# Small TensorE products issued side by side, and one output unit in three fp32r passes

## The diff under test

Time steps (two targets of 32 partitions), forget gates and decay (8 rows at partition 0, and 16 rows, now at partition 32), and router logits (two token halves, now in two banks) are issued block by block with both targets in turn. The linear attention's scores and the SSD's direct products run the heads in the inner loop, so that neighbouring matmuls use different halves of the rows, or of the columns. The second unit of the neighbourhood attention's output is made of three fp32r passes, with the splits of its two weight slots and of its input on ScalarE and VectorE.

```diff
...
 
-SPLIT_TOO = ("ssd_out", "na_in", "ple_0", "ple_1")
-SPLIT_UNITS = STAGE_UNITS | dict(ffn2_0=15, ffn2_1=15)
+SPLIT_TOO = ("ssd_out", "na_in", "na_out", "ple_0", "ple_1")
+SPLIT_UNITS = STAGE_UNITS | dict(ffn2_0=15, ffn2_1=15, na_out=1)
 
...
     silu_g = sb("silu_g", [P, SETS, 2 * T])
-    gla_w2 = sb("gla_w2", [16, T])
+    gla_w2 = sb("gla_w2", [48, T])
     ramp = sb("ramp", [P, T])
...
 
+    na_out_high = lambda s: high_area(KD * s, KD)
+    heads_hi, heads_lo = act_r[:, 8:16, :], high_area(32, 8)
+
     def ple_high(c, s):
...
     def parts_before(stage):
-        return EVEN_H + KD * [s for s in SPLIT if s != "ssd_out"].index(stage)
+        return EVEN_H + KD * [s for s in SPLIT if s not in ("ssd_out", "na_out")].index(stage)
 
...
                   sp.dma_start(dst, src).then_inc(cols_in, 16)
-                sp.dma_start(gla_w2[:, :], A["e_gla_w2"][0]).then_inc(cols_in, 16)
+                sp.dma_start(gla_w2[32:48, :], A["e_gla_w2"][0]).then_inc(cols_in, 16)
                 sp.dma_start(d_rows[:, P:P + 2], A["ssd_d_2"].rearrange("a (j g) -> j (a g)", g=2)).then_inc(cols_in, 16)
...
                 banks_free(u)
-                for s, n in ((0, 8), (1, 16)):
+                for s in range(2):
                     pe.wait_ge(slot_full[2 * u.r + s], u.full())
-                    for k in range(KD):
-                        if s == 0:
-                            ready(k)
-                        i = mm(banks[2 * u.r + s][0:n, 0:T], slot(u, s, KD)[:, k, 0:n], h(k), start=(k == 0), stop=(k == KD - 1))
+                for k in range(KD):
+                    ready(k)
+                    for s, rows in enumerate((slice(0, 8), slice(32, 48))):
+                        i = mm(banks[2 * u.r + s][rows, 0:T], slot(u, s, KD)[:, k, 0:rows.stop - rows.start], h(k),
+                               start=(k == 0), stop=(k == KD - 1))
                 i.then_inc(unit_done, 1)
...
                 for j in range(2):
-                    i = mm(bank_x[:, j * T:(j + 1) * T], gla_w2[:, j * P:(j + 1) * P], soft[0:16, 2, :], start=True, stop=True)
+                    i = mm(bank_x[:, j * T:(j + 1) * T], gla_w2[32:48, j * P:(j + 1) * P], soft[32:48, 2, :], start=True, stop=True)
                 i.then_inc(decay_ps, 1)
...
                     kd = gla_kd[:, 2 * (i % 3):2 * (i % 3) + 2, :]
-                    for hd in range(4):
-                        part = slice(DH * (hd % 2), DH * (hd % 2) + DH)
-                        q = gla_qd[part, hd // 2, i * GB:(i + 1) * GB]
-                        for s in range(2 if i >= NB // 2 else 1):
+                    for s in range(2 if i >= NB // 2 else 1):
+                        for hd in range(4):
+                            part = slice(DH * (hd % 2), DH * (hd % 2) + DH)
+                            q = gla_qd[part, hd // 2, i * GB:(i + 1) * GB]
                             col = i * GB if s == 0 else T + i * GB - P
...
                 pe.wait_ge(cols_in, 16 * (len(COL_LOADS) + 3))
-                for a in range(2):
-                    for k in range(KD):
-                        if a == 0:
-                            ready(k)
-                        i = mm(bank_x[:, a * 8:(a + 1) * 8], hT[:, k, a * P:(a + 1) * P], router[:, k, :],
-                               start=(k == 0), stop=(k == KD - 1))
+                for k in range(KD):
+                    ready(k)
+                    for a, bank in enumerate((bank_x, bank_sum)):
+                        i = mm(bank[:, 0:8], hT[:, k, a * P:(a + 1) * P], router[:, k, :], start=(k == 0), stop=(k == KD - 1))
                 i.then_inc(logit_ready, 1)
...
                     pe.wait_ge(slot_full[2 * u.r + s], u.full())
-                    for k in range(KD):
-                        if s == 0:
-                            ready(k)
+                for k in range(KD):
+                    ready(k)
+                    for s in range(2):
                         i = mm(dt_bank[NH * s:NH * (s + 1), 0:T], slot(u, s, KD)[:, k, 0:NH], h(k),
...
                             pe.wait_ge(pair_read, 2 * g)
-                    for j in range(2):
-                        hd = 2 * n + j
-                        o = pair_bank[64 * j:64 * j + 64, n * T:(n + 1) * T]
-                        f, b = (ssd_seg[g % 2][d][:, hd * 3 * P:(hd + 1) * 3 * P] for d in range(2))
-                        xf, xb = (ssd_x[g % 2][d][:, :, hd * 64:(hd + 1) * 64] for d in range(2))
-                        mm(o[:, 0:T], xf[:, 0, :], f[:, 0:T], start=True, stop=False)
-                        mm(o[:, P:T], xf[:, 1, :], f[:, T:3 * P], start=False, stop=False)
-                        mm(o[:, 0:P], xb[:, 0, :], b[:, 0:P], start=False, stop=False)
-                        i = mm(o[:, 0:T], xb[:, 1, :], b[:, P:3 * P], start=False, stop=True)
+                    for term, (d, s, out, cols) in enumerate(((0, 0, slice(0, T), slice(0, T)), (0, 1, slice(P, T), slice(T, 3 * P)),
+                                                              (1, 0, slice(0, P), slice(0, P)), (1, 1, slice(0, T), slice(P, 3 * P)))):
+                        for j in range(2):
+                            hd = 2 * n + j
+                            decay = ssd_seg[g % 2][d][:, hd * 3 * P:(hd + 1) * 3 * P]
+                            i = mm(pair_bank[64 * j:64 * j + 64, n * T:(n + 1) * T][:, out], ssd_x[g % 2][d][:, s, hd * 64:(hd + 1) * 64],
+                                   decay[:, cols], start=(term == 0), stop=(term == 3))
                     i.then_inc(pair_ready, 1)
...
 
+            def last_heads_product(u):
+
+                banks_free(u)
+                pe.wait_ge(y_low, 17)
+                for s in range(2):
+                    pe.wait_ge(w_low, slots_before("na_out", 0) + (s + 1))
+                    high, low = na_out_high(s), slot(u, s, KD, rounded=True)
+                    for t in range(2):
+                        cols = slice(t * P, (t + 1) * P)
+                        w_hi, w_lo = lambda k: high[:, k, cols], lambda k: low[:, k, cols]
+                        x_hi, x_lo = lambda k: heads_hi[:, k, :], lambda k: heads_lo[:, k, :]
+                        ins = three_passes(banks[2 * u.r + s][:, t * T:(t + 1) * T], ((w_hi, x_hi), (w_lo, x_hi), (w_hi, x_lo)), KD)
+                ins.then_inc(unit_done, 1)
+
             def out_product(stage, ready):
                 for i in range(2):
+                    if stage == "na_out" and i == 1:
+                        last_heads_product(Unit(base[stage] + i))
+                        continue
                     wide(Unit(base[stage] + i), KD, lambda k: act[:, k, :], ready if i == 0 else None)
...
                 tally.up(activation(gate_in[0:8, 2, :], banks[2 * u.r][0:8, 0:T], ACT.Identity, bias=small[0:8, FB_COL:FB_COL + 1]))
-                activation(soft[0:16, 2, :], banks[2 * u.r + 1][0:16, 0:T], ACT.Copy).then_inc(evac, 1)
+                activation(soft[32:48, 2, :], banks[2 * u.r + 1][32:48, 0:T], ACT.Copy).then_inc(evac, 1)
                 tally.wait(se)
...
 
+            def na_out():
+
+                u = Unit(base["na_out"] + 1)
+                for s in range(2):
+                    high_part(u, s, KD, na_out_high(s))
+                se.wait_ge(heads_read, n_fox // 2 + 8)
+                activation(heads_hi, act[:, 0:8, :], ACT.Copy).then_inc(y_normed, 1)
+
             def ple(stage):
...
                     na()
+                if stage == "na_out":
+                    na_out()
                 if stage == "even_ffn":
...
                 rt = lambda r, c=slice(0, 8): route[:, r:r + 2, c]
-                tally.up(vec.tensor_copy(rt(LOGIT), bank_x[:, 0:16].rearrange("p (a e) -> p a e", a=2)))
+                for a, bank in enumerate((bank_x, bank_sum)):
+                    tally.up(vec.tensor_copy(route[:, LOGIT + a, 0:8], bank[:, 0:8]))
                 tally.up(vec.memset(route[:, GATE:POS + 2, :], 0.0))
...
             def out_product(stage, gate):
+                if stage == "na_out":
+                    for s in range(2):
+                        low_part(Unit(base[stage] + 1), s, KD, na_out_high(s), slots_before(stage, 0))
+                    ve.wait_ge(y_normed, 17)
+                    nc.vector.tensor_tensor(heads_lo, act[:, 0:8, :], as_f(heads_hi), ALU.subtract).then_inc(y_low, 1)
                 for i in range(2):
...
```

## What the kernel has to compute

```python
# even mixer: forget gates (8 columns) and low-rank decay (16 columns) of the input projection
proj = h @ e_w_in                       # ... 3*512 + 8 + 2*256 + 2*512 + 16 columns
logf = log_sigmoid(proj[forget] + e_fox_fb)          # 8 heads
log_a = log_sigmoid(proj[rank16] @ e_gla_w2 + e_gla_b2) / 16
# linear attention: S_t = diag(a_t) S_{t-1} + k_t^T v_t ; o_t = q_t S_t       (4 heads, dk 64)
# mixture of experts
logits = h @ o_router                   # 1024 x 8
# SSD, forwards and backwards, 32 heads of 64
dt = softplus(dt_raw.reshape(b, s, 2, 32) + dt_bias)
scores = cb[..., None] * exp(seg)       # decays times C.B
y_diag = einsum('bcqkgj,bckgjp->bcqgjp', scores, x * dt)
# neighbourhood attention
h = h + o.reshape(b, s, 1024) @ na_w_out             # two units of 512 output columns
```

## Where the time went without the edit

| | |
|---|---|
| time, median of 3 runs | 2883.92 us (2883.28 to 2886.87) |
| profiled execution's own time | 2878.7 us |
| its span | 2877.0 us |
| TensorE matmul busy | 2782.3 us (97%) |
| TensorE weight load busy | 2421.2 us (84%) |
| VectorE busy | 1945.6 us (68%) |
| ScalarE busy | 1400.9 us (49%) |
| GpSimd busy | 277.7 us (10%) |
| share of TensorE in the chain that ended last | 86% |
| mean granted TensorE clock | 0.983 |
| DMA | 609.75 MB, mean 212 GB/s |

### Profiler output for the unedited kernel

The page is one execution under the profiler, slowest core; times in us unless marked ns, Lnnn a source line. Parts: engine busy times, 40 slices in busy tenths (PEclk is TensorE's granted clock), DMA queues, the critical chain, the costliest instruction groups (busy, mean ns, idle before and its releaser), DMA issues.

```text
span 2877.0 us, 39422 instructions
## 1 busy us (share of the span) xinstructions
PE 2782.3 (97%) x15554; PEld 2421.2 (84%) x15555; DVE 1945.6 (68%) x2301; ACT 1400.9 (49%) x1569; POOL 277.7 (10%) x251
## 2 busy tenths in 40 slices
PE   6999999999999999999999999999999999999999
PEld 5879988887888888888878888888888988996888
DVE  5466552548888888887455773785577577585775
ACT  2233323227777776775444541343555455445544
POOL 0015732300000000000001000011100010010000
PEclk9989999989999999999999999999999999999999
DMA  8836674268999999997563654433356456481553
GB/s 266 272 127 209 213 237 117 69 232 311 332 345 372 334 343 345 367 339 282 183 212 120 200 167 147 132 124 109 127 187 208 143 176 210 156 214 64 194 179 114
DMA packets 504832, 609.75 MB, mean 212 GB/s; under 512 B 50201, under 2 KB 371836, under 8 KB 504700
## 3 DMA queue, kind: packets, MB, share of 16 engines
q1 hardware_dynamic: 502224, 606.82, 63.1%
q10 hardware_dynamic: 2476, 1.06, 0.1%
HBM read 605.75 MB, written 1.05 MB: 211 GB/s over the span
## 4 chain that ended last, share of the span: by engine, by line
PE 86%; DVE 5%; DMA 3%; issue 3%; ACT 2%; POOL 1%; SPq 0%; DVEq 0%; ACTq 0%; POOLq 0%
PE bank L1485 15%; PE bank L1489 8%; PE bank L2138 7%; PE bank L1477 7%; PE bank L1302 4%; PE bank L1998 4%; PE bank L1985 4%; PE bank L1989 4%; PE bank L1871 3%; PE bank L1354 3%; PE bank L2047 3%; PE bank L2038 2%; PE bank L2039 2%; DMA ring<-in_o_exp_down 2%; PE bank L1434 1%
## 5 line engine op out<-in xcount | busy, mean ns | idle before, releaser
L3413 DVE TENSOR_TENSOR ring_r<-ring,store_area_r 128x2048 fp32r<-128x2048 f32 (+1 forms) x344 | 809.6, 2382 | 192.0 <-ACT store_area_r L2547 189.3
L2547 ACT ACTIVATE store_area_r<-ring 128x2048 fp32r<-128x2048 f32 (+1 forms) x344 | 670.8, 1974 | 232.5 <-PE bank L1489 52.2
L1485 PE MATMUL bank<-hT_sq_r,store_area_r 128*128 128x512 f32 x1368 | 343.4, 393 | 0.7 <-DVE ring_r L3413 0.7
L1485 PEld LDWEIGHTS bank<-hT_sq_r,store_area_r 128*128 128x128 f32 x1368 | 246.3, 189 | 45.2 <-DVE ring_r L3413 1.0
L2138 PE MATMUL bank<-hT,ring 128*128 128x256 f32 x1024 | 230.0, 380 | 0.0
L3888 DVE TENSOR_TENSOR ring_r<-ring,store_area_r 128x3072 fp32r<-128x3072 f32 x64 | 194.9, 3087 | 38.8 <-ACT store_area_r L3005 38.8
L2138 PEld LDWEIGHTS bank<-hT,ring 128*128 128x128 f32 x1024 | 190.8, 190 | 27.1 <-issue 3.1
L3005 ACT ACTIVATE store_area_r<-ring 128x3072 fp32r<-128x3072 f32 x64 | 163.5, 2561 | 72.5 <-DMA ring<-in_o_exp_down 57.6
L1489 PEld LDWEIGHTS bank<-hT_sq_r,ring_r 128*128 128x128 f32 x1368 | 186.6, 190 | 13.4
L1489 PE MATMUL bank<-hT_sq_r,ring_r 128*128 128x256 f32 x1368 | 190.7, 282 | 0.0
L1217 POOL TENSOR_TENSOR silu_g<-silu_g 128x768 f32<-128x768 f32 (+2 forms) x14 | 27.9, 1990 | 1662.0 <-ACT silu_g L2557 984.4
(11 more groups left out here) (578 smaller groups left out, 4760.2 us busy)
## 6 DMA issues: line engine op xcount, KB each, us to landing
ring<-in_o_exp_gate SPq DMA_DIRECT2D x88, 1024.0 KB, 7.1
ring<-in_o_exp_up SPq DMA_DIRECT2D x88, 1024.0 KB, 7.2
ring<-in_ffn_w_gu SPq DMA_DIRECT2D x88, 1024.0 KB, 6.8
ring<-in_o_exp_down SPq DMA_DIRECT2D x32, 1536.0 KB, 8.4
ring<-in_ffn_w_down SPq DMA_DIRECT2D x32, 1408.0 KB, 8.8
ring<-in_o_exp_down SPq DMA_DIRECT2D x32, 1280.0 KB, 11.2
ring<-in_ssd_w_in SPq DMA_DIRECT2D x32, 1024.0 KB, 6.8
ring<-in_e_mod_mix_w SPq DMA_DIRECT2D x12, 1024.0 KB, 8.7
```

The costliest lines, as they stand in the source:

```text
L1485: mm(bank[:, :], w_hi(k), x_both(k), start=(start and k == blocks[0]), stop=False)
L2547: activation(dst, slot(u, s, kk), ACT.Copy).then_inc(w_high, 1)
L3413: nc.vector.tensor_tensor(slot(u, s, kk, rounded=True), slot(u, s, kk), as_f(high), ALU.subtract).then_inc(w_low, 1)
```

## Measured

The edit saved 0.52% of the run time.

The changed kernel takes 2867.69 us (median of 6 runs, 2858.94 to 2869.78), against 2883.6 us for the kernel before (median of 6 runs, 2874.87 to 2886.87). The ratio is 0.9948 with a 95% interval of 0.9932 to 0.9964, so 15.9 us less by the medians, and 10.4 to 19.6 us less by the interval.

What follows compares the result with a forecast made beforehand. TensorE was taken to bound the kernel. Savings of 2.0 + 2.3 + 0.2 + 2.4 + 2.4 = 9.3 us, less a little absorbed early on, gave 2875 us, range 2869 to 2881, with chance 0.80 of faster.

Steps and rivals of the forecast that it cites:

- What bounds the kernel: Whole kernel: TensorE is busy 97% of the span with almost no idle time, so time taken out there should reach the end.
- Direct products by heads: SSD's direct products: heads already overlap by chance; issuing them in turn may give 0.3 us a group, 2.4 us over eight.
- Time steps: The 32 time-step records: side by side they fall from 7.57 us to an estimated 5.5 us, 2.0 us less.
- Forget gates: Forget gates, 8.40 us at clock 0.82 before: issued in turn they lose about 2.3 us.
- Router: Router's 32 records, 6.79 us: full 128x128 weights are loaded for 8 columns, so two banks in turn bring nothing.
- linear scores: Linear attention's scores: they already alternate in part, so the new order gives 0.2 us.
- Last output unit: Neighbourhood attention's second output unit: 64 fp32 records (13.9 us) become 96 fp32r records (11.5 us), 2.4 us less.
- the late splits: Last output unit's splits come late or push back those of the next feed-forward stage; part of a case of about 2887 us.
- What was to be absorbed by the weight stream: Early in the kernel: a little of the summed 9.3 us saving is absorbed by the weight stream.

## Afterwards

### Why the prediction was right or wrong

The kernel took 15.9 us less where 9 us were forecast. The main cause is the order of the SSD's direct products, whose neighbours now lie on different column halves. With this order alone the kernel took 0.9978 of the time before (6.3 us less); a group of two pairs of heads fell from 3.57 to 2.75 us, and the stretch that holds the eight groups from 174.86 to 168.40 us. The changed kernel with the old order of these products put back took 0.9966 of the time before (9.8 us less), which is what the other parts are worth together.

**What bounds the kernel: right.** The prediction said that TensorE is the limit there, so what it saves reaches the end. The 6.45 us that the direct products lost in the trace came back as 6.3 us in the time (interval 3.7 to 8.7).

**Direct products by heads: the step that failed.** The prediction said that their heads overlap already and that issuing them in turn may give 0.3 us a group, 2.4 us in all. The runs show 0.8 us a group, 6.45 us in all. It had set the old average of 0.112 us a record beside the 0.135 us of the attention's records. But all of the attention's records have 256 columns, and here half have 128. Full-width fp32 takes 0.218 us for a record of 256 columns; 16 such records and 16 of half the length take 16 x 0.218 + 16 x 0.109 = 5.2 us alone and 2.6 us in two equal streams. The old 3.57 us was 1 us above that bound, the new 2.75 us is close to it. The 0.135 us, from groups of only eight records, was no bound either: the 32 records of the time steps, all of 256 columns, take 0.11 us each at the full clock. The old order did overlap, but only around each change of head. In the timeline of the kernel with the old order put back the first head runs alone for 0.71 us, until its third product, and the last head's end is alone again. With all of a group's products on one column half put first, and then those on the other, a group took 4.54 us, against 2.75 us with the halves in turn and the same records (both kernels leave out the sum over the four terms), so disjoint columns are what counts and not the alternation of sums. The Trainium skill, in "TensorE: Matmul & The Clock Gate", section "Part 3: Packing small matmuls — row/col tiling", says that matmuls on different column tiles run concurrently and gives 2.38 times for three of them; these traces agree in kind, with 1.65 times for two.

**Time steps: right in size, with two errors that cancel.** The prediction said 5.5 us after, 2.0 less, from 0.135 us a record, a lower clock at the beginning and waits for normalised blocks. Three other kernels with this order of the time steps took 5.25 to 5.26 us in their traces at a mean clock of 0.67 to 0.68, and two traces of the old order show 7.58 and 7.85 us: about 2.5 us less. The waits are not there: TensorE is busy for 5.20 of 5.20 us. The lower clock cost 1.7 us (5.26 against 3.57 us), more than the 1.2 us that the prediction added for clock and waits, and the record less than its 0.135 us. The 3.57 us in the profile of the changed kernel is this order with the clock at its full level from the first record.

**Forget gates: right in kind, a little small.** The prediction said 2.3 us less; four traces of the new order take 5.09 to 6.35 us, mean 5.65, against 8.47 and 8.58 us, so 2.9 us less, with the clock of each trace mixed in.

**Router: right; linear scores: a small miss.** The prediction gave nothing for the router, since two banks in turn still load full 128x128 weights. It takes 6.82 us in both orders wherever the clock is at 0.50, and 5.68 or 5.35 us where the clock fell later. The prediction gave the linear scores 0.2 us. They take 12.07 us before and 12.04 to 12.06 us in three of the four traces after, so nothing came of it; the fourth, 11.63 us, is the trace whose clock was higher elsewhere too.

**Last output unit: right.** The prediction said 2.4 us less for three fp32r passes in place of fp32; the two units together went from 27.55 to 25.43 us, 2.1 us less. In the changed kernel's trace the splits on ScalarE and VectorE ended at 2610.96 us, 5 us before TensorE came to them at 2616.22 us, so the late splits that the prediction named as its strongest risk did not occur.

**What was to be absorbed by the weight stream: not seen.** The prediction took off a little for savings that the weight stream might swallow early on. From the end of the forget gates to the linear scores TensorE took 93.89 and 94.48 us in two traces of the old order, and 93.01, 94.96, 94.27 and 94.56 us in four of the new one, a mean of 94.2 us in both.

**The sum.** 2.9 + 2.5 + 0 + 2.1 + 6.4 = 13.9 us for the five parts, against 15.9 us measured with an interval of 10.4 to 19.6. With 6.45 us for the direct products in place of 2.4, the prediction's own sum would have been 13.3 us and the time about 2870.6 us, inside the range it gave, 2869 to 2881 us. The remaining 2 us lie within the interval and are not assigned; single stages whose code is unchanged vary by nearly that much with the clock, as the neighbourhood attention with 33.85 and 35.45 us in two traces of the same order.

### What to carry to other kernels

Before calling two streams overlapped, compute the time of the group with and without overlap from its shapes, column by column; an average over records of different lengths hid here that 0.8 of 3.57 us could go. Where narrow products on different column halves follow one another, put the half in the innermost loop, so that the overlap holds through the group and not only where one chain ends and the next begins. When a saving is read from two traces, compare the granted clock of the stretch first, multiply TensorE's busy time by it, and look for a second trace with the same order.

### What the hardware showed that was not expected

The clock after a pause is not a property of the code. In all six traces TensorE is idle for 2.96 us ahead of the time steps. In the changed kernel's trace the clock stays at 1.00 through pause and products. In the traces of three other kernels, whose program is the same as the changed kernel's up to the direct products behind the time steps, the mean clock of the time steps is 0.67 to 0.68; it is 0.81 and 0.78 in the two traces of the old order. The Trainium skill, in "TensorE: Matmul & The Clock Gate", section "Part 1: The HAM clock gate", says that the monitor behind the clock runs freely, so that the point of change varies from run to run. These traces agree that the point varies; that a free-running monitor is the reason, no run here shows.

The halves of the columns advance as two streams, and a later product can start ahead of an earlier one. With the old order of the direct products put back, the next head's first product starts at 1854.98 us, before the second record of the previous head's third product, at 1855.08 us, which the program issues first. The part that runs ahead is short: wherever the target changes once in a long row, the last four records of the one target and the first four of the next start in pairs. That is so at the change of half in the group that took 4.54 us (1856.22 to 1856.93 us), and at the change of target in the time steps of the kernel before (1753.83 to 1754.51 us). Products further ahead on the free half did not start, which is why the order of issue matters. The same page of the Trainium skill says in its section "Part 3: Packing small matmuls — row/col tiling" that matmuls start and end strictly in program order. By the starts that this trace records they do not across column halves, and the measurement decides.
